# Gated feed-forwards and down projections with one 512-column operand of high and low parts

### What does this kernel compute?

```python
D_FF_2 = 2816
def swiglu(x, w_gu, w_down):
    g, u = jnp.split(x @ w_gu, 2, axis=-1)
    return (jax.nn.silu(g) * u) @ w_down

# first block, end
ff = jnp.square(jax.nn.relu(u2 @ mlp_w1[layer])) @ mlp_w2[layer]
h = h + gate2 * ff
# second block, begin and end
x = x + 0.5 * swiglu(rmsnorm(x, ffn1_norm[l]), ffn1_w_gu[l], ffn1_w_down[l])
x = x + 0.5 * swiglu(rmsnorm(x, ffn2_norm[l]), ffn2_w_gu[l], ffn2_w_down[l])
```

### Which lines change?

In w2, in both gated feed-forwards except their first gate block, and in their down projections, the two matmuls that share the high weight part become one with 512 columns: the operand is the high block and the low block of the activations, taken as one access pattern of two pieces of 256. Its output fills the 512 columns of a PSUM bank, and the two halves have to be added afterwards. For gate and up blocks ScalarE copies the second half to SBUF, VectorE adds the first, and the scaling follows as an instruction of its own; for w2 and the down projections VectorE adds both halves to the residual, one after the other. To make the operand reachable, `u` and `u_lo` become one tensor and so do `shared` and `wide`. At the start of the kernel, ScalarE's copies of two projection outputs (`vsw0`, `vsw1`) move ahead of the squares of the memory input.

```diff
+        def both(hi, lo):
+            assert hi.tensor.name == lo.tensor.name
+            return bass.AP(rounded_view[hi.tensor.name], min(hi.offset, lo.offset), [hi.ap[0], [abs(hi.offset - lo.offset), 2], [1, T]])
...
+            def project_wide(name, k, rhs, ready=None):
+                ps = claim(name)
+                hi, lo = rhs
+                for i in range(k):
+                    chunk = at["chunk"]
+                    w_hi, w_lo = take()
+                    if ready:
+                        ready(i)
+                    give_back(mm(ps[:, 0:2 * T], w_hi, both(hi[:, i, :], lo[:, i, :]), i == 0), chunk)
+                    ins = mm(ps[:, 0:T], w_lo, R(hi[:, i, :]), stop=i == k - 1)
+                done(ins, name)
...
             for m in range(KD):
-                project(f"w2_{m}", KF, hidden_parts, ...)
+                project_wide(f"w2_{m}", KF, hidden_parts, ...)
...
-                project(f"{p}u0", KD, u_parts)
+                project_wide(f"{p}u0", KD, u_parts)
                 for m in range(1, KF2):
-                    project(f"{p}g{m}", KD, u_parts)
-                    project(f"{p}u{m}", KD, u_parts)
+                    project_wide(f"{p}g{m}", KD, u_parts)
+                    project_wide(f"{p}u{m}", KD, u_parts)
                 for m in range(KD):
-                    project(f"{p}d{m}", KF2, hidden_parts, ...)
+                    project_wide(f"{p}d{m}", KF2, hidden_parts, ...)
...
 # ScalarE
-            act.wait_ge(loaded["mem"], 16)
-            row_square(mem_squares, mem_n, ...)
             act.wait_ge(zeros_ready, 4)
             for t in range(TT):
                 output(f"vsw{t}")
...
+            act.wait_ge(loaded["mem"], 16)
+            row_square(mem_squares, mem_n, ...)
...
             def swiglu(p, before):
+                def copy_half(dst, name):
+                    output(name)
+                    a(dst, bank(name)[:, T:2 * T], ACT.Copy).then_inc(half_copied, 1)
+
                 for m in range(KF2):
-                    taken(f"{p}g{m}")
-                    a(part[:, m % 2, :], part[:, m % 2, :], ACT.Silu).then_inc(silu_ready, 1)
-                    if m:
+                    if m == 0:
+                        taken(f"{p}g0")
+                    else:
+                        if m >= 2:
+                            act.wait_ge(hidden_raw, before + m - 1)
+                        copy_half(part[:, m % 2, :], f"{p}g{m}")
                         act.wait_ge(hidden_raw, before + m)
                         round_hidden(m - 1)
+                        act.wait_ge(gate_scaled, gated_before(before) + m)
+                    a(part[:, m % 2, :], part[:, m % 2, :], ACT.Silu).then_inc(silu_ready, 1)
+                    copy_half(hidden_lo[:, m, :], f"{p}u{m}")
...
 # VectorE
+            def add_both(name, m, gate):
+                full(dve, name)
+                halves = bank(name)[:, :].rearrange("p (h t) -> p h t", h=2)
+                step(v.scalar_tensor_tensor(out=x[:, m, :], in0=halves[:, 0, :], scalar=gate, in1=x[:, m, :], op0=ALU.mult, op1=ALU.add))
+                free(v.scalar_tensor_tensor(out=x[:, m, :], in0=halves[:, 1, :], scalar=gate, in1=x[:, m, :],
+                                            op0=ALU.mult, op1=ALU.add), name)
...
+            def add_half(dst, name, copies):
+                dve.wait_ge(half_copied, copies)
+                free(v.tensor_tensor(dst, bank(name)[:, 0:T], dst, ALU.add), name)
+                evacuated(dve, name)
+
             def swiglu(p, row, before):
                 dve.wait_ge(row_rinv_ready, row + 1)
                 for m in range(KF2):
                     output(f"{p}g{m}")
-                    if m >= 2:
-                        dve.wait_ge(hidden_raw, before + m - 1)
-                    free(v.tensor_tensor(part[:, m % 2, :], bank(f"{p}g{m}")[:, 0:T], row_rinv[:, :], ALU.mult), f"{p}g{m}")
+                    if m == 0:
+                        free(v.tensor_tensor(part[:, 0, :], bank(f"{p}g0")[:, 0:T], row_rinv[:, :], ALU.mult), f"{p}g0")
+                    else:
+                        add_half(part[:, m % 2, :], f"{p}g{m}", halves_before(before) + 2 * m)
+                        v.tensor_tensor(part[:, m % 2, :], part[:, m % 2, :], row_rinv[:, :], ALU.mult).then_inc(gate_scaled, 1)
                     output(f"{p}u{m}")
-                    free(v.tensor_tensor(hidden_lo[:, m, :], bank(f"{p}u{m}")[:, 0:T], row_rinv[:, :], ALU.mult), f"{p}u{m}")
-                    taken(f"{p}u{m}")
+                    add_half(hidden_lo[:, m, :], f"{p}u{m}", halves_before(before) + 2 * m + 1)
+                    step(v.tensor_tensor(hidden_lo[:, m, :], hidden_lo[:, m, :], row_rinv[:, :], ALU.mult))
                     dve.wait_ge(silu_ready, before - KF + m + 1)
                     v.tensor_tensor(hidden_lo[:, m, :], hidden_lo[:, m, :], part[:, m % 2, :], ALU.mult).then_inc(hidden_raw, 1)
                     if m:
                         rest_of_hidden(before + m - 1, m - 1)
                 rest_of_hidden(before + KF2 - 1, KF2 - 1)
                 for m in range(KD):
-                    add_residual(f"{p}d{m}", m, 0.5)
+                    ahead(f"{p}d{m}")
+                    add_both(f"{p}d{m}", m, 0.5)
```

More of the change, by code:

```diff
@@ L376, in build @@
         x = sb("x", [P, KD, T])
-        u = sb_split("u", [P, KD, T])
-        u_lo = sb_split("u_lo", [P, KD, T])
-        shared = sb_split("shared", [P, 32, T])
+        u_both = sb_split("u", [P, 2 * KD, T])
+        u, u_lo = u_both[:, 0:KD, :], u_both[:, KD:2 * KD, :]
+        body = sb_split("body", [P, 64, T])
+        shared, wide = body[:, 0:32, :], body[:, 32:64, :]
         hidden_lo = shared
@@ L393, in build @@
         cmp_w2 = attn_a[:, 1, :].rearrange("p (w c) -> p w c", w=2)
-        wide = sb_split("wide", [P, 32, T])
         gates, merged, hidden = wide[:, 0:24, :], wide[:, 24:32, :], wide
@@ L482, in build, with gated_before, halves_before @@
         silu_ready = sem("silu_ready")
+        gate_scaled, half_copied = sem("gate_scaled"), sem("half_copied")
+        def gated_before(before):
+            return 0 if before == KF else KF2 - 1
+        def halves_before(before):
+            return 0 if before == KF else 2 * KF2 - 1
         hidden_raw, hidden_rounded, hidden_ready = sem("hidden_raw"), sem("hidden_rounded"), sem("hidden_ready")
@@ L976, in _ @@
             for m in range(KD):
-                project(f"w2_{m}", KF, hidden_parts, (lambda i: pe.wait_ge(hidden_ready, i + 1)) if m == 0 else None)
+                project_wide(f"w2_{m}", KF, hidden_parts, (lambda i: pe.wait_ge(hidden_ready, i + 1)) if m == 0 else None)
             def swiglu(p, row, before):
@@ L981, in swiglu @@
                 sum_gathered(f"x{row - ROW_1 + 1}_ss", row)
-                project(f"{p}u0", KD, u_parts)
+                project_wide(f"{p}u0", KD, u_parts)
                 for m in range(1, KF2):
-                    project(f"{p}g{m}", KD, u_parts)
-                    project(f"{p}u{m}", KD, u_parts)
+                    project_wide(f"{p}g{m}", KD, u_parts)
+                    project_wide(f"{p}u{m}", KD, u_parts)
                 for m in range(KD):
-                    project(f"{p}d{m}", KF2, hidden_parts, (lambda i: pe.wait_ge(hidden_ready, before + i + 1)) if m == 0 else None)
+                    project_wide(f"{p}d{m}", KF2, hidden_parts, (lambda i: pe.wait_ge(hidden_ready, before + i + 1)) if m == 0 else None)
             swiglu("f1", ROW_2, KF)
@@ L1343, in _ @@
                 a(R(u[:, i, :]), u_lo[:, i, :], ACT.Identity, bias=mod[:, i:i + 1]).then_inc(u_rounded, 1)
-            act.wait_ge(loaded["mem"], 16)
-            row_square(mem_squares, mem_n, lambda i: act.wait_ge(loaded["mem_end"], 16) if i == KD // 2 else None)
             act.wait_ge(zeros_ready, 4)
@@ L1353, in _ @@
                 free(a(vcat[:, t, :, 1, HD:P], src[:, :, 1, :], ACT.Copy), f"vsw{t}")
+            act.wait_ge(loaded["mem"], 16)
+            row_square(mem_squares, mem_n, lambda i: act.wait_ge(loaded["mem_end"], 16) if i == KD // 2 else None)
             for t in range(TT):
@@ L2065, in add_and_split @@
                         ahead(f"{last}{m}")
-                    add_residual(f"{last}{m}", m, gate(m), int(last == "mix2_" and m in (1, 3)), False)
+                    if last == "w2_":
+                        add_both(f"{last}{m}", m, gate(m))
+                    else:
+                        add_residual(f"{last}{m}", m, gate(m), int(m in (1, 3)), False)
                     if m:
```

### What did one profiled run look like?

The page is one execution under the profiler, slowest core; times in us unless marked ns, Lnnn a source line. Parts: engine busy times, 40 slices in busy tenths (PEclk is TensorE's granted clock), DMA queues, the critical chain, the costliest instruction groups (busy, mean ns, idle before and its releaser), DMA issues.

```text
span 1124.5 us, 21788 instructions
## 1 busy us (share of the span) xinstructions
PE 1095.5 (97%) x8478; PEld 1051.9 (94%) x8478; DVE 747.5 (66%) x1261; ACT 589.2 (52%) x1041; POOL 53.1 (5%) x83
## 2 busy tenths in 40 slices
PE   6799999999999999999999999999999999999999
PEld 3599998899899999999999998999999999999998
DVE  5767778866698854456666545676866876666643
ACT  2565656655555544444444444688644456444432
POOL 3011110000010000000000000000000011000000
PEclk9899999999999999999999999999999999999999
DMA  9769763345585555555555554444333455555553
GB/s 361 278 230 345 278 213 134 101 146 183 172 280 189 187 185 179 182 184 177 184 186 187 178 182 147 152 150 166 125 125 125 154 169 169 187 183 179 183 188 113
DMA packets 58515, 209.11 MB, mean 186 GB/s; under 512 B 7055, under 2 KB 8591, under 8 KB 57912
## 3 DMA queue, kind: packets, MB, share of 16 engines
q1 hardware_dynamic: 51320, 180.00, 48.2%
q0 software_dynamic: 7104, 27.81, 6.8%
HBM read 204.62 MB, written 3.16 MB: 185 GB/s over the span
## 4 chain that ended last, share of the span: by engine, by line
PE 87%; DMA 5%; DVE 3%; ACT 3%; issue 1%; SPq 0%; POOL 0%; DVEq 0%; ACTq 0%; POOLq 0%
PE bank L632 86%; DMA ring<-in_stream 3%; DMA shared<-bias_rows 1%; DVE ring_rounded L1668 1%; ACT rounded_rounded L1258 1%; PE bank L889 1%; ACT wide L1434 1%; DMA ada_ring<-in_ada 1%; SPq L587 0%; DVE ada_acc L1738 0%; ACT wide_rounded L1307 0%; DVE wide_rounded L1712 0%; DVE x L2002 0%; DVE part L2212 0%; DMA bias_rows<-lines 0%
## 5 line engine op out<-in xcount | busy, mean ns | idle before, releaser
L1668 DVE TENSOR_TENSOR ring_rounded<-ring,rounded_rounded 128x1024 fp32r<-128x1024 f32 x326 | 397.0, 1222 | 254.6 <-ACT rounded_rounded L1258 248.4
L632 PE MATMUL bank<-u_rounded,rounded_rounded 128*128 128x256 f32 x1528 | 438.6, 288 | 3.6 <-ACT u_rounded L1307 2.2
L1258 ACT ACTIVATE rounded_rounded<-ring 128x1024 fp32r<-128x1024 f32 x326 | 342.2, 1053 | 173.2 <-PE bank L632 149.4
L632 PE MATMUL bank<-u_rounded,ring_rounded 128*128 128x256 f32 x1528 | 431.8, 283 | 0.0
L632 PE MATMUL bank<-u_lo_rounded,rounded_rounded 128*128 128x256 f32 x1528 | 431.0, 284 | 0.5 <-DVE u_lo_rounded L2060 0.5
L632 PEld LDWEIGHTS bank<-u_rounded,rounded_rounded 128*128 128x128 f32 x1528 | 293.3, 192 | 9.9 <-issue 6.2
L632 PEld LDWEIGHTS bank<-u_lo_rounded,rounded_rounded 128*128 128x128 f32 x1528 | 292.6, 192 | 2.9 <-DVE u_lo_rounded L1714 1.5
L632 PEld LDWEIGHTS bank<-u_rounded,ring_rounded 128*128 128x128 f32 x1528 | 293.4, 192 | 0.0
L632 PE MATMUL bank<-shared_rounded,rounded_rounded 128*128 128x256 f32 x1024 | 258.6, 284 | 0.0
L632 PE MATMUL bank<-wide_rounded,rounded_rounded 128*128 128x256 f32 x832 | 222.5, 283 | 1.2 <-DVE shared_rounded L1973 1.2
L632 PE MATMUL bank<-wide_rounded,ring_rounded 128*128 128x256 f32 x736 | 208.3, 283 | 0.0
(11 more groups left out here) (286 smaller groups left out, 1053.5 us busy)
## 6 DMA issues: line engine op xcount, KB each, us to landing
ring<-in_stream SPq DMA_DIRECT2D x328, 512.0 KB, 3.3
ada_ring<-in_ada POOLq DMA_DIRECT2D x35, 512.0 KB, 6.3
wide<-in_ada SPq DMA_DIRECT2D x6, 512.0 KB, 15.7
shared<-in_ada POOLq DMA_DIRECT2D x4, 512.0 KB, 15.4
mem_parts_kept<-wide_rounded POOLq DMA_DIRECT2D x2, 1024.0 KB, 7.8
shared_rounded<-mem_parts_kept POOLq DMA_DIRECT2D x2, 1024.0 KB, 6.2
x<-in_x_t SPq DMA_DIRECT2D x2, 512.0 KB, 5.6
wide<-in_mem_t SPq DMA_DIRECT2D x2, 512.0 KB, 11.5
```

The lines of the kernel that those rows point to most:

```text
L632: return nc.tensor.matmul(out, lhs, rhs, start=start, stop=stop, skip_group_check=True)
L1258: a(R(slot_round(q)), slot_weights(n), ACT.Copy).then_inc(slot_rounded, 1)
L1668: v.tensor_tensor(R(w), w, R(slot_round(q)), ALU.subtract).then_inc(slot_split, 1)
```

### How fast was the old version?

| | before |
|---|---|
| median of 3 runs | 1126.96 us |
| profiled execution, its own time | 1126.25 us |
| its span in the profile | 1124.5 us |
| TensorE busy (matmul) | 1095.5 us, 97% |
| VectorE busy | 747.5 us, 66% |
| ScalarE busy | 589.2 us, 52% |
| mean granted TensorE clock | 0.994 |
| chain that ended last | PE 87%, DMA 5%, DVE 3%, ACT 3% |
| rounding of a slot on ScalarE (L1258) | x326, mean 1053 ns |
| subtraction of a slot on VectorE (L1668) | x326, mean 1222 ns |
| silu of a block (L1526) | x44, mean 418 ns |
| rounding of a hidden block (L1471) | x76, mean 406 ns |

### What was predicted before the run?

TensorE bounds the kernel before; in gate and up a ScalarE-VectorE loop takes over. Feed-forwards +8.5 us, w2 -3, second VectorE pass +1, stated sum +6: 1133 us, range 1118 to 1141.

### What happened to the run time?

The kernel now needs 0.55% more time.

The change made the kernel slower by half a per cent: 1132.10 us (median of 5 runs, 1131.40 to 1134.56) against 1126.96 us (5 runs, 1125.40 to 1127.42), a ratio of 1.0055 with a 95% interval of 1.004 to 1.007. The ratios in this document are taken over all executions; the medians alone give 1.0046 here. The profiled execution took 1134.56 us, the slowest of the five, and its span is 1132.8 us.

The account below looks back on a forecast made before the run.

Parts of the forecast that it names:

- The loop: Gate and up projections: ScalarE and VectorE wait on each other per block, about 6.15 us against 5.58 for TensorE.
- The price of a chunk: Changed stages on TensorE: one 512-column and one 256-column matmul cost 0.349 us, where three matmuls cost 0.360.
- The price for a feed-forward: Each gated feed-forward: +4 us from a later first down projection, late slots and a gain in other down projections.
- the other down projections: Down projections after the first in each feed-forward: they give back 1.8 us.
- The second pass of VectorE: Ends of three stages: VectorE's second pass adds about 0.4 us each, +1 us in the sum.
- The lag itself: Gate and up projections: over 21 loops, the first down projection ends about 5 us later than before.
- the late slot: Behind the first down projection of a feed-forward: weight slots come a further 1 us late.
- w2: The w2 stage, 256 of the changed chunks: its term in the sum was -3 us.
- the total of +6: Whole kernel: +8.5 us for two feed-forwards, -3 for w2, +1 for VectorE's second pass; slower by over 0.2%: chance 0.64.
- The way to the other side: Gate and up: loop closes under 5.6 us, steps overlapping more; TensorE keeps its saving, about 1113 us; chance faster 0.24.

### Why the prediction came out near the time, and which of its steps missed

**The main cause.** The change made the kernel 5.1 us slower (1126.96 to 1132.10 us) because in the gate and up projections of both gated feed-forwards the pace passed from TensorE to a loop between ScalarE and VectorE. The loop takes 6.18 us per hidden block; before, TensorE took 5.76, and with the wide operands it would take 5.55 to 5.65. ScalarE rounds the next weight slot only after a silu for which it waits on VectorE, and VectorE waits for that slot. The cause is shown by order alone: with the same instructions, but the weight slot rounded ahead of ScalarE's wait for the scaled gate, the kernel took 1109.2 us, 22.9 less. With the additions left out, all wide matmuls kept, it took 1107.4 us. With gate and up put back to three narrow matmuls, and the rest of the change kept, it took 1117.2 us. So the wide gate and up projections cost 14.9 us; two copies moved ahead at the start give back 6.7 and the wide w2 and down projections 3.3, which leaves 4.9 of the measured 5.1.

**The loop.** The prediction added up the steps from the spacing in the trace before and expected 6.15 us per block against 5.58 for TensorE. Measured: 6.18 and, in the kernel with the earlier rounding, 5.55 in one feed-forward and 5.65 in the other. Right, and without the loss in this loop the kernel would have been faster, as the 1109.2 us show.

**The price of a chunk.** Expected 0.349 us for one 512-column and one 256-column matmul, from 229 and 120 ns. Measured: 0.347 us in some stretches and 0.353 in others, w2 of every run with the wide operand among the latter. Right in size. An estimate from the Trainium skill (TensorE: Matmul & The Clock Gate, Back-to-back issue gap, the formula for an isolated matmul: columns at 2.4 GHz plus 2.5 ns) would have been 0.325 us; no run here came to that, and the measurement decides.

**The price for a feed-forward: mis-sized.** The sum put +4 us on each: the first down projection ends 5 us later, a slot behind it comes 1 us late, the other down projections give 1.8 back. The second pass of VectorE stood apart. The trace has +8.6 for the first feed-forward (190.9 to 199.5 us) and +5.3 for the second (191.5 to 196.9), some 5 us more in all. The lag itself was priced nearly right: counted from the stage before, TensorE's last matmul of the first down projection started 6.0 us later than before the change in the first feed-forward (141.1 and 135.2 us) and 5.7 in the second. What came out larger is the seam behind it. In the first feed-forward the late slot cost 2.0 us and not 1, with a table load of 1.28 us ahead of it on ScalarE, and TensorE then ran for 3.4 us at its lower clock level, another 1.5 us by estimate, for which the sum had no term. In the second the wait was 0.4 us. And at 0.353 us a chunk the other down projections give back 1.0 us and not 1.8. That the table load makes the slot late is read from the trace; no run left it out.

**w2.** Expected -3 us. Its eight outputs came 11.30 us apart and not 11.52, which is -1.8.

**The start of the kernel: the step that failed.** The sum had no term for the reordering of two PSUM copies ahead of the squares of the memory input, though it stood in the diff. Alone in the kernel before, the reordering took the time from 1127.3 to 1120.6 us, 6.7 us less. The 4.55 us in which TensorE stood idle at 47.9 us were in the trace, with ScalarE waiting for a transfer ahead of copies that freed banks; behind them TensorE ran at its lower clock level until 52 us, which by estimate cost 2 us more.

**So the total of +6 is near the measured +5.1 by luck, because errors cancelled:** 6.7 us of gain that was not seen, against some 5 us too little for the feed-forwards and 1 too much gain for w2. (The terms as given add up to +6.5.) The way to the other side that the prediction named, TensorE keeping its saving for 1113 us, is what the run with the earlier rounding reached: 1109.2 us, or about 1116 without the 6.7 us of the start. It did so by another order and not because the steps overlap more than their spacing shows.

**What stays open.** Why a chunk takes 0.347 us in some stretches and 0.353 in others, at a granted clock of 1.00 in both, was not tried. Nor was the change without its reordering at the start; that it would take about 1139 us follows only from adding up. Whether the executions that were not profiled had the stretch at the lower clock level behind the seam isn't known.

### What carries over to other kernels?

When a change puts work on helper engines that run in program order, add up the loop between them from one handover to the same handover of the next block, out of the spacing of starts, and compare it with the pace of the engine that bounds; busy shares (70% and 54% here) don't show it. If the loop is too long, look first for work whose result this block doesn't need, such as rounding a weight slot up to three projections ahead, and move it ahead of the wait: here one line was worth 22.9 us. And price every hunk of a diff, also one that seems to be tidying: the two copies at the start were worth more than the whole measured difference.

### What did the runs show of the hardware?

Matmuls of 512 and 256 columns in turn keep a spacing of 0.347 to 0.353 us a pair at the full clock, against 0.360 for three of 256 columns, so that joining two of them saves 0.007 to 0.013 us with the number of columns unchanged. The operand of two pieces of 256 columns, 8192 elements apart in the down projections and 2048 in gate and up, took the same 0.347 us in both with the additions left out. VectorE could be busy for 86% of a stretch, reading PSUM banks while TensorE wrote others, with TensorE's spacing at its best value of 0.347 us. A wait of TensorE can cost more than its own length: in the profiled execution of before the 4.55 us at the start, and in that of after the 1.86 us at the seam, stood beside a stretch at the lower clock level (1.2 GHz), which by estimate cost 2 and 1.5 us on top. It isn't so at each wait: ahead of the mixing stage TensorE waits 2.2 us in both profiled executions without the wide operand, and the clock behind it is at the lower level in before (0.50 from 691 to 694 us) and at the full one with the two copies moved (1.00 from 683 to 692).
